# Five weight slabs of a decoder trunk multiplied as fp32 from the raw buffer, with x normalised in quarters

## The edit

The first slab behind norms (0, 0), (0, 1), (0, 2), (1, 0) and the first slab behind the embedding of layer 0 are no longer split: TensorE multiplies them in one fp32 instruction for each 128 rows, from the raw buffer and from unsplit x (`direct_slab`). The first half of x is normalised by VectorE in two quarters; TensorE turns two tiles at a time, VectorE signals each scaled tile, and the split of that half follows behind the four tiles. The idle products behind the turns go; three of them, or the last quarter of the embedding's first product, stand between the first and second pair of turns. The turns of the embedding's result are put inside a later slab, behind its second product. ScalarE and VectorE split one slab further ahead of a norm.

```diff
+    DIRECT = {FIRST["q", 0], FIRST["up", 0, 1], FIRST["ple_gate", 0], FIRST["up", 1, 0], FIRST["conv_in", 1]}
+    SPLIT = [n for n in range(N_SLABS) if n not in DIRECT]
+    PARTS = [sum(m <= n for m in SPLIT) for n in range(N_SLABS)]
...
-        IDLE_BANK, AFTER_TURN = 6, 14
-        BEFORE_TURN = {(0, 1): 22, (0, 2): 0, (1, 0): 22, (1, 1): 38, (1, 2): 20}
+        IDLE_BANK, BETWEEN_TURNS, AFTER_TURN = 0, 3, 14
+        BEFORE_TURN = {(0, 1): 19, (0, 2): 1, (1, 0): 19, (1, 1): 38, (1, 2): 20}
...
 # VectorE and ScalarE, split_to
+                    if n in DIRECT:
+                        continue
...
 # VectorE, norm
+                split_to(last + (1 if g == "O" else 3 if which == 2 else 2))
...
+                else:
+                    for p in range(2):
+                        normalise(p * QUARTER, QUARTER).then_inc(normed_ready[g][0], 1)
+                    for d in range(PER):
+                        if d % 2 == 0:
+                            dve.wait_ge(x_turned[g], 3 * i + d // 2 + 1)
+                        scale_tile(d).then_inc(xT_ready[g][0], 1)
+                    split_half(0, r)
...
 # TensorE
+            def direct_slab(n, b, refresh, late):
+
+                pe.wait_ge(loaded[SLOT[n]], 16 * SLOT_LOAD[n])
+                for k in range(PER):
+                    pe.wait_ge(xT_ready["M"][0], 4 * refresh - 3 + k)
+                    last = nc.tensor.matmul(bank[b][0:MAIN, :], cols(x, k, "M"), raw[SLOT[n]][:, k * HALF:(k + 1) * HALF],
+                                            start=k == 0, stop=False)
+                    if late is not None and k == 1:
+                        late()
+                return last
...
                 for s in range(QUADS):
-                    x_slab(n + s, s, banks, "M", HALF, refresh).then_inc(slab_used, 1)
+                    if n + s in DIRECT:
+                        last = direct_slab(n + s, banks["M"], refresh, late[s])
+                    else:
+                        last = x_slab(n + s, s, banks, "M", HALF, refresh, late[s])
+                    last.then_inc(slab_used, 1)
...
+            def turn_x(g, i, banks, between=None):
                 n = TOK[g]
+                for p in range(PER):
+                    h = p // 2
+                    pe.wait_ge(normed_ready[g][h], 1 if g == "E" else 2 * i + 1 + p if h == 0 else i + 1)
+                    for d in (2 * p, 2 * p + 1):
+                        last = turn(x_tile(banks[g], d, n), normed[g][0:n, d * P:(d + 1) * P], n)
+                    if p != 2 and (g != "E" or p % 2):
+                        last.then_inc(x_turned[g], 1)
+                    if between is not None and p == 0:
+                        between()
...
                 else:
                     x_job(n0, {"M": GATE_BANKS[0]}, X_OF[layer, 2])
-                    x_job(n0 + 2, {"M": GATE_BANKS[1]}, between=lambda: turn_added(0))
-                turn_added(1)
+                    x_job(n0 + 2, {"M": GATE_BANKS[1]}, late=(None, lambda: turn_added(0)))
+                return lambda: turn_added(1)
...
-                    ffn(layer, 0, X_OF["ple", 0])
+                    ffn(layer, 0, X_OF["ple", 0], late=turn_last)
...
+                if layer == 0:
+                    embedding_products(layer, ((0, 0), (1, 0), (0, 1)))
+                    norm(layer, 2, lambda: embedding_products(layer, ((1, 1),)))
```

More of the change, by code:

```diff
@@ L39 @@
 QUADS = 2
+QUARTER = 256
 PER = DT // QUADS
@@ L117, in build_program, with ring @@
     SLOT, SLOT_AFTER, SLOT_LOAD = plan_slots(N_SLABS, GROWN_AT)
+    DIRECT = {FIRST["q", 0], FIRST["up", 0, 1], FIRST["ple_gate", 0], FIRST["up", 1, 0], FIRST["conv_in", 1]}
+    SPLIT = [n for n in range(N_SLABS) if n not in DIRECT]
+    PARTS = [sum(m <= n for m in SPLIT) for n in range(N_SLABS)]
+    def ring(n):
+        return (PARTS[n] - 1) % RING
     ctx = ExitStack()
@@ L295, in build_program @@
         FIRST_DOWN_BANKS, DOWN_BANKS = {"E": (4, 5), "M": (6, 7)}, {"M": (1, 3), "O": (3, 5)}
-        FIRST_X_BANKS, X_BANKS = {"E": (0, 1), "M": (2, 3)}, {"M": (7, 2), "O": (7, 2)}
+        FIRST_X_BANKS, X_BANKS = {"E": (0, 0, 1), "M": (2, 1, 3)}, {"M": (7, 6, 2), "O": (7, 7, 2)}
+        ADDED_BANKS = (7, 2)
         OUT_BANKS = ((3, 5), (3, 4))
@@ L314, in build_program @@
         PACKED, PACKED_FFN = ((1, 1), (1, 2)), (1, 1)
-        HALF_STEPS = (2, 1)
+        HALF_STEPS, PART_STEPS = (4, 1), (2, 1)
         FFN_SCALE = 0.5 / ALPHA
@@ L367, in tiles, with x_tile @@
             return bank[b][:, at:at + n * width].rearrange("p (k t) -> p k t", k=n)
+        def x_tile(banks, d, n):
+            b = banks[0 if d < 2 else 1 if d < PER else 2]
+            return bank[b][:, d % PER * n:(d % PER + 1) * n]
         def sums(g, banks, h):
@@ L455, in split_to @@
                 for n in range(done[0], min(last + 1, N_SLABS)):
+                    done[0] = n + 1
+                    if n in DIRECT:
+                        continue
                     act.wait_ge(loaded[SLOT[n]], 16 * SLOT_LOAD[n])
[L458 to L462, removed]
+                    if PARTS[n] > RING:
+                        act.wait_ge(slab_used, SPLIT[PARTS[n] - 1 - RING] + 1)
+                    nc.scalar.activation(w_hi[:, ring(n), :], raw[SLOT[n]][:, :], ACT.Copy).then_inc(hi_ready, 1)
             def warm(func):
@@ L603, in refresh @@
             def refresh(g, i, h, r, banks):
-                act.wait_ge(x_turned[g], (0 if g == "E" else QUADS * i) + h + 1)
-                src = tiles(banks[g][h], PER, TOK[g])
+                act.wait_ge(x_turned[g], h + 1 if g == "E" else 3 * i + 3)
                 for k in range(PER):
                     d = h * PER + k
-                    ins = nc.scalar.activation(cols(x, d, g), src[:, k, :], ACT.Identity,
+                    ins = nc.scalar.activation(cols(x, d, g), x_tile(banks[g], d, TOK[g]), ACT.Identity,
                                                scale=gb[:, 0, i, d:d + 1], bias=gb[:, 1, i, d:d + 1])
@@ L618, in norm @@
                 g = "O" if (layer, which) in PACKED else "M"
-                split_to(last + 2)
+                split_to(last + (2 if g == "O" or (layer, which) == (0, 0) else 3))
                 if g == "O":
@@ L626, in norm @@
                 normalise(g, i, 1, banks)
-                if (layer, which) != (0, 0):
+                if g == "O":
                     split_to(last + 3)
@@ L777, in split_to @@
                 for n in range(done[0], min(last + 1, N_SLABS)):
-                    dve.wait_ge(hi_ready, n + 1)
-                    s = n % RING
+                    done[0] = n + 1
+                    if n in DIRECT:
+                        continue
+                    dve.wait_ge(hi_ready, PARTS[n])
+                    s = ring(n)
                     nc.vector.tensor_tensor(w_lo[SLOT[n]][:, :], raw[SLOT[n]][:, :], w_hi[:, s, :].bitcast(F32),
                                             ALU.subtract).then_inc(lo_ready, 1)
-                    done[0] = n + 1
             def low(dst, whole, high, signal):
@@ L943, in split_half @@
             def split_half(h, r):
-                steps = HALF_STEPS[h]
-                dve.wait_ge(xT_ready["M"][h], steps * r)
+                steps = PART_STEPS[h]
+                dve.wait_ge(xT_ready["M"][h], HALF_STEPS[h] * r)
                 nc.vector.tensor_copy(quad(x_hi, h, "M"), quad(x, h, "M")).then_inc(x_hi_ready["M"][h], steps)
@@ L957, in norm @@
                 i, r, first = 3 * layer + which, X_OF[layer, which], (layer, which) == (0, 0)
-                split_to(last + (2 if (layer, which) == (0, 2) or first else 1))
                 g = "O" if (layer, which) in PACKED else "M"
                 n = TOK[g]
+                split_to(last + (1 if g == "O" else 3 if which == 2 else 2))
                 def whole_sums(h):
@@ L980, in norm, with normalise @@
                 scale_and_shift(g, shift_ready[g])
[L981 to L986, removed]
+                src = x_banks(layer, which)[g]
                 def scale_tile(d):
-                    return nc.vector.tensor_scalar(cols(x, d, g), src[:, d, :], gb[:, 0, i, d:d + 1],
+                    return nc.vector.tensor_scalar(cols(x, d, g), x_tile(src, d, n), gb[:, 0, i, d:d + 1],
                                                    gb[:, 1, i, d:d + 1], ALU.mult, ALU.add)
+                def normalise(at, size):
+                    return nc.vector.tensor_scalar(normed[g][0:n, at:at + size], sums(g, banks, 0)[:, at:at + size],
+                                                   stats2[g][0:n, 0:1], dev[g][0:n, 1:2], ALU.subtract, ALU.mult)
                 def pair_high(p):
-                    dve.wait_ge(xT_ready[g][0], 2 * r - 1 + p)
+                    dve.wait_ge(xT_ready[g][0], 4 * r - 2 + 2 * p)
                     nc.vector.tensor_copy(x_high(slice(2 * p, 2 * p + 2), g), pair(x, p, g)).then_inc(x_hi_ready[g][0], 1)
@@ L999, in pair_low @@
                     low(x_low(k, g), pair(x, p, g), x_high(k, g), x_lo_ready[g][0])
```

(94 more changed lines are left out.)

3 lines of the change are left out of this document (2 added, 1 removed).

## The program it belongs to

```python
for i in range(2):
    ff1 = (silu(x @ w_gate[i,0]) * (x @ w_up[i,0])) @ w_down[i,0]
    x = layer_norm(ALPHA * x + 0.5 * ff1, ln_g[i,0], ln_b[i,0])      # norm (i, 0)
    mix = attention_and_sgu(x @ ab_w_in) @ ab_w_out if i == 0 else short_conv_mixer(x)
    x = layer_norm(ALPHA * x + mix, ln_g[i,1], ln_b[i,1])            # norm (i, 1)
    ff2 = (silu(x @ w_gate[i,1]) * (x @ w_up[i,1])) @ w_down[i,1]
    x = layer_norm(ALPHA * x + 0.5 * ff2, ln_g[i,2], ln_b[i,2])      # norm (i, 2)
    x = x + (p[i] @ ple_w_proj[i]) * sigmoid(x @ ple_w_gate[i])      # embedding
```

## The kernel as it stood

| | |
|---|---|
| time before, median of 3 (lowest, highest) | 640.14 us (615.86, 672.59) |
| profiled execution, its own time | 617.51 us |
| its span on the slowest core (2) | 615.7 us |
| spans of the 8 cores | 609.4 to 615.7 us |
| granted TensorE clock, cores | 0.991 to 1.000 |
| PE, DVE, ACT busy | 94%, 80%, 69% |
| DMA | 180.10 MB, mean 292 GB/s |
| chain of waits that ended last | PE 68%, DVE 19%, ACT 7%, DMA 3% |

### Its profile

One profiled execution on the slowest core, in us unless ns is written; L12 is line 12 of the kernel. 1 busy time (PEld: TensorE's weight loads), 2 busy tenths in 40 slices (PEclk: granted clock), 3 DMA queues, 4 the chain that ended last, 5 costly groups with the idle time before them and its releaser, 6 DMA issues.

```text
span 615.7 us, 7987 instructions; the slowest of 8 cores (609.4 to 615.7 us)
## 1 busy us (share of the span) xinstructions
PE 575.8 (94%) x3137; PEld 426.1 (69%) x3137; DVE 495.6 (80%) x531; ACT 422.9 (69%) x489; POOL 7.0 (1%) x14
## 2 busy tenths in 40 slices
PE   2899999999999989999999899999999989788996
PEld 2899999999988757556656556656575575455663
DVE  3578876765568878889888899889779989899895
ACT  4666656652458766777875877777757579799874
POOL 1001000000000010000000000000000000000000
PEclk9999999999999999999999999999999999799999
DMA  8999999756669554999999999999999999999940
GB/s 215 328 287 307 332 338 330 269 211 220 227 229 327 204 210 153 331 322 329 345 337 342 314 327 344 337 338 340 310 334 343 337 345 330 313 341 340 333 162 17
DMA packets 27974, 180.10 MB, mean 292 GB/s; under 512 B 4893, under 2 KB 5215, under 8 KB 6561
## 3 DMA queue, kind: packets, MB, share of 16 engines
q1 hardware_dynamic: 27937, 179.59, 87.4%
HBM read 179.31 MB, written 0.26 MB: 292 GB/s over the span
## 4 chain that ended last, share of the span: by engine, by line
PE 68%; DVE 19%; ACT 7%; DMA 3%; issue 2%; SPq 1%; DVEq 0%; ACTq 0%
DVE w_lo L780 14%; PE bank L1199 13%; PE bank L1201 13%; PE bank L1200 13%; PE bank L1398 9%; PE bank L1360 5%; ACT w_hi L461 5%; PE bank L1400 4%; PE bank L1467 3%; DMA raw<-weights 3%; PE bank L1362 2%; PE bank L1318 2%; PE bank L1266 1%; PE bank L1263 1%; ACT L466 1%
## 5 line engine op out<-in xcount | busy, mean ns | idle before, releaser
L780 DVE TENSOR_TENSOR w_lo<-raw,w_hi 128x2048 fp32r<-128x2048 f32 x167 | 377.7, 2287 | 38.8 <-ACT w_hi L461 38.0
L461 ACT ACTIVATE w_hi<-raw 128x2048 fp32r<-128x2048 f32 x167 | 314.0, 1908 | 13.7 <-PE bank L1201 9.0
L1398 PE MATMUL bank<-x_parts,w_hi 128*128 128x388 f32 x352 | 106.4, 371 | 13.6 <-DVE w_lo L785 11.5
L1199 PE MATMUL bank<-w_hi,x_parts 128*66 128x512 f32 (+3 forms) x288 | 112.4, 390 | 0.9 <-DVE w_lo L780 0.9
L1201 PE MATMUL bank<-w_hi,x_parts 128*66 128x512 f32 (+3 forms) x288 | 111.7, 388 | 0.0
L1200 PE MATMUL bank<-w_lo,x_parts 128*66 128x512 f32 (+3 forms) x288 | 111.6, 388 | 0.0
L1400 PE MATMUL bank<-x_parts,w_lo 128*128 128x194 f32 x352 | 90.4, 257 | 0.0
L1398 PEld LDWEIGHTS bank<-x_parts,w_hi 128*128 128x128 f32 x352 | 67.8, 193 | 15.2 <-issue 10.9
L1400 PEld LDWEIGHTS bank<-x_parts,w_lo 128*128 128x128 f32 x352 | 68.8, 195 | 0.0
L1199 PEld LDWEIGHTS bank<-w_hi,x_parts 128*66 128x66 f32 (+1 forms) x288 | 40.4, 140 | 25.4 <-DVE w_lo L780 2.1
L1201 PEld LDWEIGHTS bank<-w_hi,x_parts 128*66 128x66 f32 (+1 forms) x288 | 40.0, 139 | 25.2
(11 more groups left out here) (181 smaller groups left out, 557.9 us busy)
## 6 DMA issues: line engine op xcount, KB each, us to landing
raw<-weights SPq DMA_DIRECT2D x167, 1024.0 KB, 16.3
raw<-weights SPq DMA_DIRECT2D x4, 256.0 KB, 8.4
raw<-weights SPq DMA_DIRECT2D x2, 512.0 KB, 10.2
x<-xT SPq DMA_DIRECT2D x2, 388.0 KB, 6.3
sgu_gain<-sgu_gb SPq DMA_DIRECT2D x1, 512.0 KB
spatial_E<-sgu_wT SPq DMA_DIRECT2D x1, 264.0 KB
outT<-x SPq DMA_DIRECT2D x2, 128.0 KB, 2.0
spatial_M<-sgu_wT SPq DMA_DIRECT2D x1, 136.1 KB
```

The costliest lines, as they stand in the source:

```text
L461: nc.scalar.activation(w_hi[:, n % RING, :], raw[SLOT[n]][:, :], ACT.Copy).then_inc(hi_ready, 1)
L780: nc.vector.tensor_tensor(w_lo[SLOT[n]][:, :], raw[SLOT[n]][:, :], w_hi[:, s, :].bitcast(F32), ALU.subtract).then_inc(lo_ready, 1)
L1199: nc.tensor.matmul(out, a_hi, w_hi[:, n % RING, c], start=start, stop=False)
L1398: nc.tensor.matmul(bank[b][:, 0:2 * WIN], w_hi[:, f % RING, c], x_parts[:, k, :, :].rearrange("p s t -> p (s t)"), start=(k == 0), stop=False)
```

## Timing with the edit

New time over old: 0.9959, so close to no change.

The changed kernel takes 613.65 us (median of 7 runs, lowest 612.0) where the kernel before takes 616.05 (7 runs, lowest 614.95): a ratio of 0.9959, 95% interval 0.9946 to 0.9973. It is faster by 2.4 us; 6.4 were forecast. Slow runs (670.17 us once with the changed kernel, one die at a granted clock of 0.82 to 0.85; 640.14 and 672.59 us with the kernel before) stay out of the ratio. The profiled execution took 613.48 us; spans of its cores go from 607.0 to 611.7 us, against 609.4 to 615.7 before.

A forecast was written before the change was run, and what follows sets the result against it. TensorE, 94% busy, was taken to set the end wherever the change acts. About 1.15 us at each of three norms, 0.9 at norm (0, 2) and 2 at the embedding made 6.4 off some 616: 609.5 us, range 604 to 617.

The forecast's parts named there:

- The price of fp32: At each unsplit slab: one fp32 product of 512 columns costs 0.85 us against 0.69 for three passes; a slab loses 0.65.
- Norms (0, 1) and (1, 0): First slabs behind these two norms: first product 1.8 us earlier, less 0.65 for fp32, net gain about 1.15 us each.
- Norm (0, 0): First slab behind the norm ahead of the attention: net gain of about 1.15 us.
- what TensorE gains at a norm should reach the end: At the norms: TensorE, 94% busy, sets the end; VectorE and the DMA engines run slightly ahead of it.
- The embedding of layer 0: TensorE's 1.55 us wait for second turns is filled; less 0.65 for fp32, with a shorter low-part wait, about 2 us gained.
- norm (0, 2): Norm ahead of the embedding, its wait already filled with the embedding's products: gain of about 0.9 us.
- the next slab now fills that: At the embedding: the next slab, needing no split of x's second half at once, fills TensorE's 1.55 us wait.
- The way to slower: Without idle products the clock halves at the norms: four direct slabs cost 3.4 us each, 13.7 in all, giving 623 us.

## Looking back

### Why the prediction was right in direction and wrong in size

The forecast was 609.5 us, 6.4 faster; the kernel takes 613.65, 2.4 faster, inside the range of 604 to 617. The main cause: TensorE had been taken as the bound at every place where the change acts, and at two of five it is not. There VectorE and ScalarE, which split the weights and x, decide when TensorE goes on. At the attention's head a first slab begun 1.6 us later cost the stage nothing (58.6 us either way); behind the embedding, taking a low part and a split of x out of TensorE's way brought 0.77 us although TensorE then had 0.67 us more to do.

- The price of fp32 was right: 0.85 us a product forecast, 0.86 measured, 0.67 a slab more than three passes.
- Norms (0, 1) and (1, 0), ahead of the second feed-forward part of layer 0 and of the convolution, were right: about 1.15 us each forecast, 1.0 each measured. The first product came 1.60 us earlier, not 1.8, since three idle products and six turns stand ahead of it in TensorE's order. Both parts of the change bring something: with the normalising in quarters kept and these two slabs split again, the stages lost 0.63 us of their 1.0, as the first product then wants three more tiles scaled and its x copied and subtracted again.
- Norm (0, 0), ahead of the attention, was wrong: 1.15 us forecast, none measured. This is the first step that failed, "what TensorE gains at a norm should reach the end", with VectorE taken to run ahead of TensorE. TensorE does finish its first slab about 0.9 us sooner, and a few slabs on it waits for low parts that it did not wait for before (0.3 us at one, 0.2 at another); counted from the norm's statistics, its lead is about 0.1 us behind the second of them. VectorE waits there for high parts, and ScalarE, which makes them, goes without a pause through these and the early rows' norm. With this slab alone split again TensorE begins it 1.6 us later and the stage takes 58.6 us, as with fp32 at full clock (58.56) and as before (58.53). That TensorE does not set the pace is shown by this; that ScalarE does is read from the waits, as no run took work off it there.
- The embedding of layer 0 was wrong by half: its wait and norm (0, 2) ahead of it were to bring 2.9 us, and brought 1.8. Of this 0.8 came at the norm as forecast (0.9; the second slab behind it begins 0.8 us sooner) and 1.0 at the embedding (2 forecast). This is the second step that failed: "the next slab now fills that". Of the 2 us only 0.9 had been worked out (a wait of 1.55 us less 0.65 for fp32); the rest was put to a shorter wait for the next low part without a sum, and that wait was 0.74 us. The turns were put inside the fp32 slab, and TensorE came there 1.2 us sooner, but VectorE, which makes their input, came no sooner: it still makes a low part (2.28 us) between the embedding's two products, and began the second one at 17.6 us behind the norm's statistics, 17.3 before. So 1.24 us of wait remained. Putting the product first moved it to 1.16 us behind the slab and the stage from 112.38 to 112.30; taking the low part and the split of x's second half out of the way, by a second fp32 slab, brought the stage to 111.61. A part of VectorE's lateness may be the change's own: its idle time ahead of the first addition grew from 0.62 to 1.43 us, as the first turns were put behind the second product of a slab. No run puts these turns back.
- The way to slower, half clock at the norms, did not come at the norms: the granted clock is 1.00 around each of the four on every core. A fall came late in the attention: 5 of 8 cores in the profile of the changed kernel against 1 before, 0.66 us each, 0.4 in the mean. With idle products in that part's waits no core fell.

The terms add up for the mean of the cores. At full clock the change saves 1.0 + 1.8 + 1.0 = 3.8 us; the half-clock stretches in the attention take 0.4 of it, which leaves 3.4. In the runs that enter the ratio the mean span of the eight cores is 608.65 us; for the kernel before, run beside the experiments, it is 612.0 to 612.1: 3.4 less. The 2.4 us of the medians are of the slowest core, and what became of the 1 us between the two was not settled: cores come to the first norm between 173.6 and 177.7 us, and stretches at half clock in the packed feed-forward (89.65 us without, 90.4 to 90.9 with one, 91.7 with a longer one) came and went in all kernels. Such a difference is too small for the time of the slowest core: the kernel with two slabs split again, whose stages lost 0.63 us twice, took 612.84 us, no more than the changed kernel.

The Trainium skill (TensorE: Matmul & The Clock Gate, Part 1) knows a full and a half clock, granted by how busy the array has been. It calls the number of slow products at a kernel's start variable from run to run. The trace shows both levels, and a like variation in the middle of the kernel: cores of one execution, doing the same work, differ by 0.66 us in the attention and by whether the stretch is there.

### What to carry to other kernels

An engine that is 94% busy still need not be the bound at the place that a change touches: before a wait is counted as gain, follow the engines that feed the next two or three steps and add up their work from the same starting point. A wait that VectorE's sum of work set here moved when the order changed and went when work went. Where stages have a marker of their own, such as a norm's statistics, cutting each core's span there shows gains of 0.1 us that the time of the slowest core hides.

### What the runs showed of the hardware

A fp32 product of 512 columns takes 0.86 us at full clock against 0.23 for one fp32r pass, so an unsplit slab costs TensorE 3.44 us instead of 2.77 and saves ScalarE 1.91 and VectorE 2.29. Behind the first norm, stages that a change leaves alone repeat to 0.1 us between cores and between kernels as long as the granted clock is full, and a stretch at half clock shows in them as 0.66 us in the attention and as 0.8 to 1.3, or 2.1 where it is longer, in the packed feed-forward.
